# The last expert block and the closing stage of a two-layer decoder trunk, rearranged on one Trainium2 core

## The chip, the core and the metric

The kernel is one program on one NeuronCore of a Trainium2 chip. The core has a matrix engine (TensorE, PE in the profile; its weight loads are PEld), a vector engine (VectorE, DVE), an activation engine (ScalarE, ACT), a general engine (GpSimd, POOL) and SyncE (SP), which here only issues transfers. Each engine runs its own list of instructions in order and waits on semaphores for the others. The metric is the device time of one execution in microseconds. The kernel before took 1839.54 us, the median of three runs (1837.26 to 1840.51).

## What is computed

The reference runs two layers of a decoder trunk on 264 tokens (256 of a prompt, 8 samples). Layer 1 ends in a mixture of experts, then a gated per-layer input, then the final norm:

```
x = x + sum over experts e of gates[:, e] * (silu(hn @ w_g[e]) * (hn @ w_u[e])) @ w_down[e]
gate = sigmoid(rms_norm(x, norm_ple_g[1]) @ w_ple_gate[1])
x = x + gate * (p[1] @ w_ple[1])
y = rms_norm(x, norm_final_g)            # y_prompt: 256 rows, y_sample: 8 rows, 1024 wide
```

The model width is 1024, an expert is 3584 wide, and each token uses 2 of 8 experts.

## The kernel before, in words

Everything is held transposed: `x` is 8 tiles of 128 features by 264 tokens. Weights come as chunks of 128 x 2048 floats. SyncE loads a chunk into `raw` (6 slots), ScalarE rounds it into `whi` (L780), and VectorE puts the remainder into `wlo` (L1233); both have 3 slots. TensorE multiplies in three products, high by high, high by low and low by high, so every operand has a high and a low part. The order on each engine is written out by hand; there is no scheduler. A cast of chunk c on ScalarE waits until TensorE has begun chunk c-2 (`chunk_begun`), which frees the slot, and the casts are issued two chunks ahead (`AHEAD`).

An expert is worked on for 128 gathered tokens in seven turns of six chunks: four `up` chunks (L1557 to L1561, banks 2 and 3 of PSUM), and two `down` chunks (L1575 to L1579), which add the product of the turn before into banks 0 and 1. `product` (L1122) makes `aam`, `turn` (L1587) transposes it on TensorE into bank 4, `hi` (L698, ScalarE) and `lo` (L1126, VectorE) split it into `actT_h` and `actT_l`. After the last group of the last expert there is no further `up` chunk, so `turn`, `hi`, `lo` and the last `down` follow one after another:

```
            turn(last * 7 + 6)
            pe.wait_ge(aTl_done, last * 7 + 7)
            down(b + 4, last * 7 + 6, False, True)
            pe.wait_ge(yl_done, last * 2 + 2)
            scatter(last, range(KT), (5, 6, 2, 3, 4))
```

Then `outputs` scales the result and splits it into `yh` (L704) and `yl` (L1110), in two halves of 512 columns. `scatter` (L1596, L1597) brings it back to the tokens, one of 8 tiles at a time, and VectorE adds each to `x` (L1117). A single semaphore step `moe_done` follows all eight. Only then do `split_x` (L786 on ScalarE to `xh`, L1239 on VectorE to `xl`), the squares of the norm (L491 to L494 on GpSimd for tiles 0 to 4, `more_squares` L1253 to L1257 on VectorE for tiles 5 to 7) and the gate product begin.

The gate product is four chunks of two tiles, 24 matmuls a tile (L1703 to L1707). Tile p is written to bank p modulo 3 (`RING`), and `free` waits until VectorE has taken tile p-3 (`take`, L1274). `take` multiplies by `rstd`, which comes from the column sums (`stat`, L1733 and L1734, run on TensorE after the first chunk), a square root on ScalarE (L795) and a reciprocal with one Newton step on VectorE. `add` (L979, L981) completes two tiles of `x`. The end is the final norm: TensorE turns `x` back while scaling it (L1899), with its own column sums (L1894), ScalarE writes the left half (L911) and VectorE the right half (L1461) of three token tiles, and SyncE sends eight transfers (L466 to L469), in the order of the halves.

## Time and profile before

| quantity | value |
|---|---|
| median of three runs | 1839.54 us |
| the profiled execution, its own time | 1839.91 us |
| its span | 1837.9 us |
| TensorE busy, matmul | 1779.7 us, 97% of the span |
| VectorE busy | 1433.2 us, 78% |
| ScalarE busy | 1070.3 us, 58% |
| GpSimd busy | 143.0 us, 8% |
| mean granted clock of TensorE | 0.983 |

The span goes from the first to the last record of the profiled execution; 2.0 us of its own time lie outside it. The shares are averages over stages with different limits. The change touches only what runs from 1766 us to the end of the span, some 70 of 1838 us. So the rows below are of that stretch; times in them are microseconds from the start of the span.

### The profile page before, as it was taken

The page shows a single profiled execution, that of the slowest core. Times are in us where ns is not written, and L with a number is a line of the kernel's source. Part 1 is how long each engine was busy: PE and PEld are TensorE (multiplying, and loading weights), DVE is VectorE, ACT ScalarE, POOL GpSimd, SP SyncE. Part 2 cuts the span into 40 slices and gives each one's busy share as a digit, 9 for nine tenths or more (in the row PEclk, how much of TensorE's full clock was granted, in tenths as well). Part 3 has the DMA queues.
Part 4 walks back from the last instruction along what each step waited for, and adds up shares of the span by engine and source line. Part 5 has one row for each costly group of instructions (what it writes and reads, how often), then busy time and mean ns, then how long its engine had stood idle before and what let it go on. Part 6 is the DMA issues. An engine that isn't in the chain of part 4 may idle for free.

```text
span 1837.9 us, 27954 instructions
## 1 busy us (share of the span) xinstructions
PE 1779.7 (97%) x10609; PEld 1574.4 (86%) x10609; DVE 1433.2 (78%) x1317; ACT 1070.3 (58%) x869; POOL 143.0 (8%) x153
## 2 busy tenths in 40 slices
PE   5999999999989999899999999999999999999987
PEld 5989999999989899778888888888888888888866
DVE  5774776556687746588898988988988989989885
ACT  3324544334543345377777776777777677767763
POOL 3101220000231022200000000000000000000002
PEclk9999999999999999899999999999999999999998
DMA  9555455655655544299999999999999999999950
GB/s 298 186 163 155 145 178 168 197 184 160 206 161 173 160 144 155 87 331 366 340 348 364 341 359 339 361 357 331 357 368 329 358 351 347 355 342 360 366 213 24
DMA packets 278305, 483.70 MB, mean 263 GB/s; under 512 B 7952, under 2 KB 126944, under 8 KB 278236
## 3 DMA queue, kind: packets, MB, share of 16 engines
q1 hardware_dynamic: 275159, 473.06, 74.2%
q0 software_dynamic: 2880, 9.56, 1.9%
q8 instruction: 49, 0.80, 0.2%
q10 hardware_dynamic: 196, 0.11, 0.0%
q14 instruction: 21, 0.16, 0.0%
HBM read 476.83 MB, written 5.87 MB: 263 GB/s over the span
## 4 chain that ended last, share of the span: by engine, by line
PE 88%; DVE 7%; ACT 2%; issue 1%; DMA 1%; POOL 0%; SPq 0%; DVEq 0%; ACTq 0%; POOLq 0%
PE PS L1557 11%; PE PS L1561 11%; PE PS L1560 11%; PE PS L1703 10%; PE PS L1706 10%; PE PS L1707 10%; PE PS L1575 6%; PE PS L1578 6%; PE PS L1579 6%; DVE wlo L1233 3%; ACT whi L780 1%; PE PS L1537 1%; PE PS L1587 1%; PE PS L1798 1%; DMA raw<-in_w_in 1%
## 5 line engine op out<-in xcount | busy, mean ns | idle before, releaser
L1233 DVE TENSOR_TENSOR wlo<-raw,whi 128x2048 fp32r<-128x2048 f32 x450 | 1037.1, 2308 | 250.7 <-ACT whi L780 245.0
L780 ACT ACTIVATE whi<-raw 128x2048 fp32r<-128x2048 f32 x450 | 862.3, 1918 | 416.3 <-PE PS L1703 194.3
L1703 PE MATMUL PS<-xh,whi 128*128 128x264 f32 x1280 | 375.4, 293 | 20.2 <-DVE xl L1239 16.7
L1706 PE MATMUL PS<-xl,whi 128*128 128x264 f32 x1280 | 370.1, 289 | 0.0
L1707 PE MATMUL PS<-xh,wlo 128*128 128x264 f32 x1280 | 369.7, 289 | 0.0
L1557 PE MATMUL PS<-whi,xh 128*128 128x512 f32 x896 | 354.2, 395 | 1.0 <-DVE wlo L1233 0.9
L1561 PE MATMUL PS<-whi,xl 128*128 128x512 f32 x896 | 350.4, 391 | 0.0
L1560 PE MATMUL PS<-wlo,xh 128*128 128x512 f32 x896 | 349.2, 390 | 0.0
L1703 PEld LDWEIGHTS PS<-xh,whi 128*128 128x128 f32 x1280 | 248.7, 194 | 22.5 <-issue 8.3
L1706 PEld LDWEIGHTS PS<-xl,whi 128*128 128x128 f32 x1280 | 249.1, 195 | 0.3
L1707 PEld LDWEIGHTS PS<-xh,wlo 128*128 128x128 f32 x1280 | 247.6, 193 | 0.0
L1561 PEld LDWEIGHTS PS<-whi,xl 128*128 128x128 f32 x896 | 168.3, 188 | 36.7
L1557 PEld LDWEIGHTS PS<-whi,xh 128*128 128x128 f32 x896 | 168.3, 188 | 35.3 <-issue 1.3
L1560 PEld LDWEIGHTS PS<-wlo,xh 128*128 128x128 f32 x896 | 168.5, 188 | 33.2
L1575 PE MATMUL PS<-whi,fr 128*128 128x512 f32 x448 | 178.4, 398 | 2.1 <-DVE fr L1126 2.1
L1578 PE MATMUL PS<-wlo,fr 128*128 128x512 f32 x448 | 177.0, 395 | 0.0
L1579 PE MATMUL PS<-whi,fr 128*128 128x512 f32 x448 | 176.8, 395 | 0.0
L1703 PE MATMUL PS<-fr,whi 128*128 128x264 f32 x480 | 137.5, 286 | 3.1 <-DVE z L1407 2.0
L1707 PE MATMUL PS<-fr,wlo 128*128 128x264 f32 x480 | 136.3, 284 | 0.0
L1706 PE MATMUL PS<-fr,whi 128*128 128x264 f32 x480 | 136.0, 283 | 0.0
L491 POOL TENSOR_TENSOR sacc<-x 128x264 f32<-128x264 f32 x7 | 4.8, 681 | 1296.1 <-DVEq L1211 1032.6
L1575 PEld LDWEIGHTS PS<-whi,fr 128*128 128x128 f32 x448 | 84.1, 188 | 21.9 <-DVE wlo L1233 2.3
(263 smaller groups left out, 1700.1 us busy)
## 6 DMA issues: line engine op xcount, KB each, us to landing
raw<-in_w_exp_gu SPq DMA_DIRECT2D x224, 1024.0 KB, 5.8
raw<-in_w_exp_down SPq DMA_DIRECT2D x112, 1024.0 KB, 5.6
raw<-in_w_in SPq DMA_DIRECT2D x44, 1024.0 KB, 5.2
raw<-in_w_dense_gu SPq DMA_DIRECT2D x28, 1024.0 KB, 5.1
raw<-in_w_dense_down SPq DMA_DIRECT2D x16, 896.0 KB, 5.2
raw<-in_w_o SPq DMA_DIRECT2D x8, 1024.0 KB, 5.1
raw<-in_w_ple_gate SPq DMA_DIRECT2D x8, 1024.0 KB, 5.2
scr<-in_state_ret POOLq DMA_DIRECT2D x8, 512.0 KB, 4.8
```

Of the source, the lines that this page charges most:

```text
L780: nc.scalar.activation(whi[:, c % CAST, :], raw[:, c % RAW, :], ACT.Copy).then_inc(hi_done, 1)
L1233: v.tensor_tensor(wlo[:, c % CAST, :], raw[:, c % RAW, :], whi[:, c % CAST, :].bitcast(F32), ALU.subtract).then_inc(lo_done, 1)
L1537: ins = mm(PS[:, 5 + h, :], sel[:, i, :], tok[:, i, 512 * h:512 * h + 512], start=n == 0 and i == 0, stop=n == 1 and i == 2)
L1557: ins = mm(PS[:, bank, :], gh[:, 128 * kk:128 * kk + 128], wh, start=kk == 0, stop=False)
L1560: mm(PS[:, bank, :], gh[:, 128 * kk:128 * kk + 128], wl, start=False, stop=False)
L1561: ins = mm(PS[:, bank, :], gl[:, 128 * kk:128 * kk + 128], wh, start=False, stop=kk == 7)
L1575: ins = mm(PS[:, h, :], ah, wh, start=first and kk == 0, stop=False)
L1578: mm(PS[:, h, :], ah, wl, start=False, stop=False)
L1579: ins = mm(PS[:, h, :], al, wh, start=False, stop=last and kk == 3)
L1703: ins = mm(out, wh, ah, start=first, stop=False)
L1706: mm(out, wh, al, start=False, stop=False)
L1707: return mm(out, wl, ah, start=False, stop=last)
```

## The change

Five things are rewritten, all after the last `up` chunk of the last expert.

1. In the last group of the last expert (`tail`), the `down` chunk pair is taken apart into two calls of `down_chunk`, and `turn(m)` stands between them. VectorE makes the product before the cast that stood ahead of it. `hi` and `lo` are done in halves of 256 columns: the first half before the last cast of the group, the second after it.
2. The last `down` waits for each half by itself, and its second chunk is ordered by output half, so that a new semaphore `y_left` tells of the left half after 6 of 12 matmuls. The scatter starts on four tiles when the left half is split.
3. The scatter uses five banks by a table. `moe_done` steps once for each tile added to `x`, and splitting of a tile follows the addition of the next. `more_squares` comes after all eight splits.
4. The first two tiles of the gate product are worked on together, six matmuls for each tile of `x`. The eight tiles use seven banks (`PG_BANK`, bank 3 is kept for `stat`), so the only waits on `tile_taken` are those of tiles 6 and 7. `stat(5)` is run after the third tile instead of the second.
5. The eight output transfers become four: two on SyncE, one on GpSimd, one on ScalarE.

```diff
+        LAST_BANK = (5, 6, 2, 3, 4, 5, 6, 2)
+        PG_BANK = (0, 1, 2, 4, 5, 6, 1, 2)
...
             if norm == 5:
-                return moe_done, 1
+                return moe_done, j + 1
...
-            for i in range(3):
-                for hf, half in enumerate((out_left, out_right)):
...
-            sp.wait_ge(out_sent, 128)
+            for i in (0, 2):
+                sp.wait_ge(out_left, i + 1)
+                sp.wait_ge(out_right, i + 1)
+                n = min(TT, SEQ - TT * i)
+                sp.dma_start(O["y_prompt"][0, TT * i:TT * i + n, :], xtok[0:n, i, :]).then_inc(out_sent, 16)
+            sp.wait_ge(out_sent, 48)
...
             squares(6)
+            pool.wait_ge(out_left, 2)
+            pool.wait_ge(out_right, 2)
+            pool.dma_start(O["y_prompt"][0, TT:2 * TT, :], xtok[:, 1, :]).then_inc(out_mid, 16)
+            pool.wait_ge(out_mid, 16)
...
+            act.wait_ge(out_left, 3)
+            act.wait_ge(out_right, 3)
+            act.dma_start(O["y_sample"][:, 0, :], xtok[SEQ - 2 * TT:TT, 2, :]).then_inc(out_sent, 16)
...
# ScalarE, after the last item
-            hi(last * 7 + 6)
+            act.wait_ge(chunk_begun, RAW * (last * 7 + 6) + b + 5)
+            hi_half(last * 7 + 6, 1)
             for s in range(2):
                 cast(b + 4 + s + AHEAD, last * 7 + 6)
-            outputs(last)
+            for i in range(2):
+                act.wait_ge(*((y_ready, last + 1) if i else (y_left, 1)))
+                nc.scalar.activation(yh[:, 512 * i:512 * i + 512], PS[:, i, :], ACT.Copy,
+                                     scale=sgate[:, 0:1]).then_inc(yh_done, 1)
...
# VectorE, after the last item
-            lo(last * 7 + 6)
+            lo_half(last * 7 + 6, 1)
             for s in range(2):
                 cast(b + 4 + s + AHEAD, last * 7 + 6)
             outputs(last)
-            scattered(last, range(KT), (5, 6, 2, 3, 4))
-            dve.wait_ge(scat_taken, last * 8 + 8)
-            dve.nop().then_inc(moe_done, 1)
             for j in range(KT):
-                split_x(40, 5, j)
-                if j == 4:
-                    more_squares()
+                dve.wait_ge(scat_ready, last * 8 + j + 1)
+                v.tensor_tensor(x[:, j, :], PS[:, LAST_BANK[j], 0:T], x[:, j, :], ALU.add).then_inc(moe_done, 1)
+                if j > 0:
+                    split_x(40, 5, j - 1)
+            split_x(40, 5, 7)
+            dve.wait_ge(moe_done, KT)
+            more_squares()
...
# TensorE, after the last item
-            turn(last * 7 + 6)
-            pe.wait_ge(aTl_done, last * 7 + 7)
-            down(b + 4, last * 7 + 6, False, True)
+            for s in range(2):
+                pe.wait_ge(aTl_done, last * 7 + 7 + s)
+                down_chunk(b + 4, last * 7 + 6, s, False, True, halves=s == 1)
+            pe.wait_ge(yl_done, last * 2 + 1)
+            scatter(last, range(4), True)
             pe.wait_ge(yl_done, last * 2 + 2)
-            scatter(last, range(KT), (5, 6, 2, 3, 4))
-            pe.wait_ge(moe_done, 1)
-            ple_pe(pe, chunk, stat, 1, n * (NE * MOE_TURNS))
+            scatter(last, range(4, 8), True)
+
+            t, turns = TB[1]["pg"], n * (NE * MOE_TURNS)
+            ready(CB[1]["pg"], turns)
+            wide = CB[1]["pg"] % CAST
+            for k in range(KT):
+                pe.wait_ge(xl_ready, 40 + k + 1)
+                for i in range(2):
+                    at = 256 * k + 128 * i
+                    ins = three(PS[:, bank_of(t + i), 0:T], whi[:, wide, at:at + 128], wlo[:, wide, at:at + 128],
+                                xht[:, k, :], xlt[:, k, :], k == 0, k == 7, k == 0 and i == 0)
+                    if k == 7:
+                        ins.then_inc(tile_ready, 1)
+            for i in range(1, 4):
+                c = CB[1]["pg"] + i
+                ready(c, turns)
+                for h in range(2):
+                    j = 2 * i + h
+                    if j >= 6:
+                        pe.wait_ge(tile_taken, t + j - 4)
...
+                    if j == 2:
+                        stat(5)
```

In the list of TensorE the end of the last group read as follows before. L1575 to L1579 are the `down` matmuls, L1587 is `turn`, whose two rows are its four transposes.

```order
L1578 MATMUL PS<-wlo,fr 128x512
L1579 MATMUL PS<-whi,fr 128x512
L1585 REGISTER_ALU
L1587 MATMUL PS<-con,z 128x128 [waits aa_done]
L1587 MATMUL PS<-con,z 128x128 x3
L1693 ISA [waits aTl_done]
L1575 MATMUL PS<-whi,fr 128x512 [waits lo_done]
```

In the changed kernel it reads so; L1609 to L1613 are the `down` matmuls of the second chunk of the same group, L1627 is `turn`.

```order
L1612 MATMUL PS<-wlo,fr 128x512
L1613 MATMUL PS<-whi,fr 128x512
L1625 REGISTER_ALU
L1627 MATMUL PS<-con,z 128x128 [waits aa_done]
L1627 MATMUL PS<-con,z 128x128 x3
L1768 REGISTER_ALU
L1609 MATMUL PS<-whi,fr 128x512 [waits lo_done]
```

The transposes have moved 12 matmuls up, and what follows them is no longer a wait for `aTl_done`, but the second chunk of the same `down`.

On VectorE, the stretch from the last additions to `x` (L1117) through the splits (L1239) and squares (L1253 to L1257) to the next cast (L1233) was this before:

```order
L1117 TENSOR_TENSOR x<-PS,x 128x264 [waits scat_ready]
L1239 SCALAR_TENSOR_TENSOR xl<-x,vec,xh 128x264 [waits scat_taken,xh_ready]
L1239 SCALAR_TENSOR_TENSOR xl<-x,vec,xh 128x264 [waits xh_ready] x4
L1253 TENSOR_TENSOR nwt<-x 128x264
L1256 TENSOR_TENSOR sq_root<-x 128x264
L1257 TENSOR_TENSOR nwt<-nwt,sq_root 128x264 [waits dve_chain]
L1256 TENSOR_TENSOR sq_root<-x 128x264 [waits dve_chain]
L1257 TENSOR_TENSOR nwt<-nwt,sq_root 128x264 [waits dve_chain]
L1239 SCALAR_TENSOR_TENSOR xl<-x,vec,xh 128x264 [waits xh_ready] x3
L1232 ISA
L1233 TENSOR_TENSOR wlo<-raw,whi 128x2048 [waits hi_done]
```

In the changed kernel additions (L1244) and splits (L1273) alternate, of which the last ones and what follows are these; L1287 to L1291 are the squares, L1267 is the cast.

```order
L1244 TENSOR_TENSOR x<-PS,x 128x264 [waits scat_ready]
L1273 SCALAR_TENSOR_TENSOR xl<-x,vec,xh 128x264 [waits xh_ready]
L1243 REGISTER_ALU
L1244 TENSOR_TENSOR x<-PS,x 128x264 [waits scat_ready]
L1273 SCALAR_TENSOR_TENSOR xl<-x,vec,xh 128x264 [waits xh_ready] x2
L1287 TENSOR_TENSOR nwt<-x 128x264 [waits moe_done]
L1290 TENSOR_TENSOR sq_root<-x 128x264
L1291 TENSOR_TENSOR nwt<-nwt,sq_root 128x264 [waits dve_chain]
L1290 TENSOR_TENSOR sq_root<-x 128x264 [waits dve_chain]
L1291 TENSOR_TENSOR nwt<-nwt,sq_root 128x264 [waits dve_chain]
L1266 ISA
```

The squares have moved behind the last three splits, and no split waits for all eight additions any more.

## Rows read from the trace of the kernel before

**Rows 1.** The timeline from the last group: start, length, engine, line, operation, [idle <- releaser].

```profile
1763.18 4.67 DVE L1233 TENSOR_TENSOR wlo<-raw,whi 128x2048 fp32r<-128x2048 f32 x2 [0.66 <-ACT whi L780]
...
1771.16 2.28 DVE L1233 TENSOR_TENSOR wlo<-raw,whi 128x2048 fp32r<-128x2048 f32 x1
...
1771.50 0.60 PE L1587 MATMUL PS<-con,z 128*128 128x128 f32 x4
...
1774.18 0.49 PE L1575 MATMUL PS<-whi,fr 128*128 128x512 f32 x1 [2.08 <-DVE fr L1126]
```

**Rows 2.** The timeline from the last cast before the outputs to the scatter.

```profile
1779.46 2.29 DVE L1233 TENSOR_TENSOR wlo<-raw,whi 128x2048 fp32r<-128x2048 f32 x1 [0.52 <-ACT whi L780]
...
1780.08 1.26 ACT L704 ACTIVATE xh<-PS,sgate 128x512 fp32r<-128x512 f32 x2 [0.65 <-PE PS L1579]
...
1781.67 1.40 DVE L1110 SCALAR_TENSOR_TENSOR xl<-PS,sgate,xh 128x512 fp32r<-128x512 f32 x2
...
1783.13 0.39 PE L1596 MATMUL PS<-pl,xh 128*128 128x264 f32 x1 [3.09 <-DVE xl L1110]
```

**Rows 3.** The timeline from the additions to the last splits.

```profile
1783.68 3.01 DVE L1117 TENSOR_TENSOR x<-PS,x 128x264 f32<-128x264 f32 x8 [0.61 <-PE PS L1597]
...
1786.89 0.62 POOL L491 TENSOR_TENSOR sacc<-x 128x264 f32<-128x264 f32 x1 [1032.57 <-DVEq L1211]
...
1787.33 3.83 DVE L1239 SCALAR_TENSOR_TENSOR xl<-x,vec,xh 128x264 fp32r<-128x264 f32 x5 [0.64 <-ACT xh L786]
...
1793.39 0.81 POOL L494 TENSOR_TENSOR sacc<-sacc,sq 128x264 f32<-128x264 f32 x1
...
1794.88 1.29 DVE L1239 SCALAR_TENSOR_TENSOR xl<-x,vec,xh 128x264 fp32r<-128x264 f32 x3
1795.42 0.59 PE L1703 MATMUL PS<-xh,whi 128*128 128x264 f32 x1 [3.17 <-DVE xl L1239]
```

**Rows 4.** Stretches: PE, PEld, DVE, ACT, POOL busy (x), PEclk, DMA share, GB/s.

```profile
1796.00:1800.00 4.00, 4.00 (x21) 4.00 (x20) 2.37 (x2) 0.00 (x0) 0.00 (x0) 0.50 0.00 0
...
1808.00:1812.00 4.00, 4.00 (x34) 4.00 (x34) 3.90 (x7) 2.30 (x4) 0.43 (x1) 1.00 0.02 4
```

**Rows 5.** The chain that ended last, a piece at half clock: start, length, what.

```profile
1798.20 0.22 PE PS L1707
```

**Rows 6.** The timeline from the column sums to the takes.

```profile
1802.13 0.61 PE L1733 MATMUL PS<-nwt,con 128*128 128x264 f32 x2
...
1807.31 0.77 DVE L1274 TENSOR_TENSOR z<-PS,rstd 128x264 f32<-128x264 f32 x2
1807.80 0.39 PE L1703 MATMUL PS<-xh,whi 128*128 128x264 f32 x1 [1.71 <-DVE z L1274]
...
1808.00 2.28 DVE L1233 TENSOR_TENSOR wlo<-raw,whi 128x2048 fp32r<-128x2048 f32 x1
...
1812.71 0.43 DVE L1274 TENSOR_TENSOR z<-PS,rstd 128x264 f32<-128x264 f32 x1
```

**Rows 7.** The timeline beside GpSimd's squares, then to the final matmuls.

```profile
1813.53 0.75 POOL L494 TENSOR_TENSOR sacc<-sacc,sq 128x264 f32<-128x264 f32 x1
...
1813.90 0.43 DVE L1274 TENSOR_TENSOR z<-PS,rstd 128x264 f32<-128x264 f32 x1 [0.75 <-PE PS L1707]
...
1822.67 0.43 DVE L1274 TENSOR_TENSOR z<-PS,rstd 128x264 f32<-128x264 f32 x1 [0.49 <-PE PS L1707]
...
1823.39 4.13 PE L1899 MATMUL PS<-scr,x 128*88 128x128 f32 x36 [0.83 <-DVE z L1274]
```

**Rows 8.** The timeline of the last outputs and their transfers.

```profile
1830.35 2.06 DVE L1461 TENSOR_SCALAR z<-PS,frs 88x512 f32<-88x512 f32 x3 [0.22 <-PE PS L1899]
1831.05 1.78 SPq L466 DMA_DIRECT2D out_y_prompt<-z  x4
...
1835.11 0.33 SPq L469 DMA_DIRECT2D out_y_sample<-z  x1
```

**Rows 9.** SyncE's waits: engine, line, releaser: us in total, times, longest.

```profile
SPq L148 <- DMA out_y_sample<-z: 2.0, 1, 2.0
```

**Rows 10.** Transfers: queue, count, KB each, median us from issue to landing.

```profile
out_ret_prompt<-scr POOLq DMA_DIRECT2D x2, 256.0 KB, 3.4
...
out_conv_sample<-scr POOLq DMA_DIRECT2D x2, 32.0 KB, 4.6
```

104 lines of the change are left out of this document (67 added, 37 removed).

## The prediction, made before the changed kernel had been run

> **What bounds the kernel now.** I read the page's shares first, then the chain that ended last, the waits and the timeline after 1766 us, then the granted clock by stretches. TensorE is busy for 97% of the span, so time can go only where TensorE stands still, where its clock is low, or after its last matmul. Ahead of 1766 us nothing is edited. Behind it stand four gaps. TensorE waits 2.08 us for the product's low part [rows 1]. It waits 3.09 us for the outputs' low part [rows 2]. It waits 3.17 us for the sixth split, because VectorE does five operations of squares ahead of it, and GpSimd runs beside [rows 3]. It waits 1.71 us for a free bank until `rstd` is there [rows 6]. The clock is a fifth loss: the stretch from 1796 to 1800 us has 0.50 (1.2 GHz), and a matmul takes 0.22 us of the chain there; from 1808 us the clock is 1.00 (2.4 GHz) [rows 4, 5]. At 2.4 GHz five tiles take from 1807.80 to about 1822.67 us, 2.97 us a tile or 0.124 us for each of its 24 matmuls [rows 6, 7]. After the last result, at 1830.35 + 2.06 = 1832.41 us, SyncE is still issuing until 1835.44 us and waits 2.0 us for the landing [rows 8, 9].
>
> The sum is made against the profiled execution, 1839.91 us, which lies 0.37 us above the median of the runs shown.
>
> **Step 1, the product between the chunks: -2.1 us.** The four transposes cost TensorE the same at either place (0.60 us) [rows 1]. They now lie ahead of 12 matmuls that need nothing of them. What could be late next? VectorE is free at 1767.85 us [rows 1], makes the product (0.7 us, as the half output of 512 columns), and the cast behind it ends near 1770.9 us. The first low half, half a tile, is done near 1771.3 us. TensorE needs it at 1774.18 - 2.08 = 1772.1 us. The last cast of the group starts when TensorE has begun the delayed chunk and ScalarE has split a half and cast, near 1771.9 us, ends at 1774.2 us, and the second low half at 1774.6 us; TensorE needs it at 1774.9 us. So the cover is 0.3 us, and if it fails, some 0.5 us comes back.
>
> **Step 2, outputs and scatter by halves: -0.7 us.** The first half of the outputs cannot start when TensorE gives it, since the cast of the second gate chunk stands ahead of it on VectorE. That cast ended at 1781.75 us and moves with step 1 to 1779.65 us. One low half takes 1.40 / 2 = 0.70 us [rows 2], so the scatter starts at 1780.35 us instead of 1783.13 us. Together 2.8 us, of which 2.1 are step 1.
>
> **Step 3, tile by tile up to the column sums: -4.4 us.** An addition reads PSUM and takes 0.38 us (3.01 / 8). A split takes 0.77 us beside GpSimd's squares (3.83 / 5), and 0.43 us without them (1.29 / 3) [rows 3]. The additions will run beside GpSimd too. The nearest row is a `take`, which also reads PSUM and takes 0.43 us while GpSimd works [rows 7], so I let them be unslowed. First addition near 1781.0 us (0.55 us behind the first scatter matmul, as before [rows 2, 3]); GpSimd starts near 1781.4 us and needs 7.3 us (1786.89 to 1794.20 us [rows 3]). Two additions, six pairs of split and addition at 1.17 us, and two fast splits end near 1789.9 us. A tile of `x` gives TensorE six matmuls, 0.74 us, less than the 1.17 us in which VectorE delivers it. So at 2.4 GHz TensorE ends the first two tiles near 1791.0 us. At 1.2 GHz it needs 1.32 us for six, 10.6 us from 1783.7 us, when the last scatter has found its bank: 1794.3 us. The third tile takes 2.97 us, so the column sums start at 1794.0 us, or with everything at 1.2 GHz at 1799.6 us. The squares of VectorE, at most the 3.8 us between its fifth and sixth split of before, end by 1793.7 us and are hidden behind that tile; without the third tile ahead of `stat` they would cost up to 2.7 us. I take 1794.9 us, one short stretch at 1.2 GHz. Before it was 1802.13 us [rows 6]: 7.2 us earlier, 2.8 of them already counted.
>
> **Step 4, seven banks: -4.2 us.** From the column sums to the first take it is 5.18 us, to the cast 5.87 us, and to the fourth take 10.58 us [rows 6], all in VectorE's own order, which does not change. A take with a pair of `add` is 12.71 - 10.28 = 2.4 to 2.5 us [rows 6]. So the fourth take is followed by take and `add` twice, and by two lone takes of 0.4 us: the eighth take stands at 10.58 + 2 x (0.37 + 2.51) = 16.3 us, and the final matmuls 0.72 us later [rows 7], at 17.1 us. TensorE, no longer held by banks, needs at most 1.2 us for the sums (two like the row of 0.61 us) and five tiles of 2.97 us, then the same 0.72 us: 16.8 us. VectorE bounds it by 0.3 us. Before it was 1823.39 - 1802.13 = 21.3 us [rows 6, 7]. The final matmuls start near 1812.0 us, 11.4 us earlier. Up to the last result nothing else is edited.
>
> **Step 5, four transfers: -2.0 us.** Before, the last landing is 1835.44 + 2.0 = 1837.4 us in the old count [rows 8, 9]. On SyncE the last transfer now is issued at 1832.4 us in 0.4 us (1.78 / 4) and lands 2.0 us later: 1834.9 us, 2.5 us earlier. On ScalarE it is the same. GpSimd's transfer starts when the second of three tiles is ready (1830.35 + 2 x 0.69 = 1831.7 us), and its like landed in 3.4 to 4.6 us [rows 10]: 1835.1 to 1836.3 us, so 1.1 to 2.3 us earlier. The lower bound's transfer is nearer in size (256 KB against 352 KB), and the higher ran beside other traffic; I take 3.7 us. The Trainium skill ("DMA: Bandwidth & Descriptors", Issuing engines are not separate DMA queues) says that starting transfers from several engines saves only the sequencer time of the issue, usually small beside the transfer. By that rule step 5 would give little. Here the issues alone cover 1831.05 to 1835.44 us [rows 8].
>
> Sum: 2.1 + 0.7 + 4.4 + 4.2 + 2.0 = 13.4 us. 1839.91 - 13.4 = 1826.5 us, and with the median 0.37 us lower 1826.1 us.
>
> **The rivals.**
>
> A, the forecast, 1824.6 to 1828: 58%.
>
> B, the clock takes part of it back. Before, it was low after the gaps of 2.08 and 3.09 us and came back only behind an unbroken run of matmuls that began at 1795.42 us [rows 1 to 4]. Now one gap of some 2.5 us is left, but for 10 us TensorE works 0.74 us of each 1.17. Against it: at 1.2 GHz the same work fills TensorE, and unbroken work brought the clock back. If it is low up to the sums, they start at 1799.6 us instead of 1794.9: 4.7 us, 1830.8 us. Half of that is as likely, 1828.5 us. 22%. The Trainium skill ("TensorE: Matmul & The Clock Gate", What's actually happening) says that low is the default and that activity releases it, which speaks for the return as soon as TensorE is filled.
>
> C, the transfers give nothing (GpSimd's is slow to land), 1828.1 us: 9%. For it: 4.6 us for 32 KB [rows 10].
>
> D, better: the splits are not slowed, so a pair takes 0.81 us; the splits end 2.2 us earlier and TensorE near 1790.2 us; with that the final matmuls gain 1.7 us, and 0.5 us in the transfers: 1823.9 us. 7%. Against it stands the 0.77 us of five splits in a row [rows 3].
>
> E, slower: the clock stays at 1.2 GHz through the gate tiles. A tile costs 24 x 0.22 = 5.3 us there, 2.3 more. With the sums at 1799.6 us, TensorE instead of VectorE bounds the rest, 9.0 us of the gain are left, and each slow tile takes 2.3: from four slow tiles behind the sums on the kernel is slower. With all five and a slow final stage (7 us more) it is 1849 us. 3%. Against it: those matmuls are unbroken, and such a run had 1.00 [rows 4].
>
> F, the change does not do what it says: tile 6 waits for the second take, if the sums are late, and the ring's wait is back, 1.7 us and a tile: 1830.4 us. 1%; the first two takes come 5.9 us behind the sums, tile 6 8.9 us.
>
> **How the numbers follow.** What a measurement of this kernel can tell from no change is about 0.2%, 3.7 us. A, B, C, D and F are all more than that below 1839.54 us; a part of B that is worse than its price, 2%, falls within. Faster 95%, same 2%, slower 3%. The range goes from D with a run at the favourable end of the spread before (1837.26 against 1839.54 us) to the full price of B: 1822.8 to 1831.0 us.
>
> **What would show it.** Step 1: no idle time of TensorE between `turn` and the last `down`. Step 2: the scatter near 1780.4 us, idle 2.5 us. Step 3: splits at 0.8 us while GpSimd works, the column sums at 1794 to 1796 us, no gap of 3 us. Step 4: no wait of the gate matmuls for VectorE's takes, the final matmuls 17 us behind the sums. Step 5: the last landing 3 us behind the last result, by GpSimd's transfer. I am wrong if the clock is low for more than about 10 us after 1780 us, if the additions are slowed to 0.8 us as well (3 us), or if GpSimd's transfer lands later than 4.6 us behind its issue.

## The result, and the profile after

The changed kernel took 1832.73 us, the median of 20 runs (1827.49 to 1837.73), against 1839.17 us for the kernel before beside it (20 runs, 1836.92 to 1846.62). The ratio is 0.9957, with a 95% interval of 0.9947 to 0.9967: 6.4 us less by the medians, 6.1 to 9.7 us by the interval. It is faster, as forecast, but by about half of the 13.4 us, and 1832.73 us lies above the range of 1822.8 to 1831.0 us.

The profiled execution took 1833.42 us, with a span of 1831.2 us and a mean granted clock of 0.982. Before it was 1839.91 us, 1837.9 us and 0.983. To compare the two traces, all times are now counted from an anchor: 0.23 us behind the start of the last `up` product, where the `down` products of the last group begin and the edited stretch starts. It lies at 1765.90 us before and at 1768.91 us after. Every instruction ahead of it is the same, so its 3.0 us are no work of the change.

| us from the anchor | before | forecast | after |
|---|---|---|---|
| scatter starts (steps 1, 2) | 17.23 | -2.8 | 14.23 (-3.0) |
| scatter to column sums (step 3) | 19.0 | -4.4 | 12.3 (-6.7) |
| sums to final matmuls (step 4) | 21.3 | -4.2 | 18.3 (-2.9) |
| final matmuls to last result | 9.0 | 0 | 10.7 (+1.7) |
| last result to the end (step 5) | 5.5 | -2.0 | 6.7 (+1.2) |
| whole closing stretch | 72.0 | -13.4 | 62.3 (-9.7) |

The timeline of the changed kernel, steps 1 and 2 (start, length, engine, line, operation, idle time and releaser):

```profile
1768.68 0.40 PE L1593 MATMUL PS<-whi,xl 128*128 128x512 f32 x1
...
1771.71 0.60 PE L1627 MATMUL PS<-con,z 128*128 128x128 f32 x4
...
1772.07 0.48 PE L1609 MATMUL PS<-whi,fr 128*128 128x512 f32 x1
...
1772.35 0.39 ACT L712 ACTIVATE fr<-PS 128x256 fp32r<-128x256 f32 x1 [1.08 <-PE PS L1627]
...
1773.64 0.42 DVE L1170 TENSOR_TENSOR fr<-PS,fr 128x256 fp32r<-128x256 f32 x1
...
1782.34 1.41 DVE L1133 SCALAR_TENSOR_TENSOR xl<-PS,sgate,xh 128x512 fp32r<-128x512 f32 x2
1783.14 0.39 PE L1638 MATMUL PS<-pl,xh 128*128 128x264 f32 x1 [2.44 <-DVE xl L1133]
```

The transposes (L1627) now stand between the two `down` chunks, and the first `down` product behind them has no idle time; the 2.08 us of [rows 1] are gone. The last `down` does not wait either: its chunks begin at 1774.95 and 1777.75 us, and the low halves that they need were done at 1774.06 and 1777.21 us. The scatter starts behind the first low half and waits 2.44 us instead of the 3.09 us of [rows 2].

Step 3, VectorE and, at the end, the column sums:

```profile
1785.90 0.42 DVE L1244 TENSOR_TENSOR x<-PS,x 128x264 f32<-128x264 f32 x1
1786.24 0.64 DVE L1273 SCALAR_TENSOR_TENSOR xl<-x,vec,xh 128x264 fp32r<-128x264 f32 x1
...
1786.80 0.42 DVE L1244 TENSOR_TENSOR x<-PS,x 128x264 f32<-128x264 f32 x1
1787.14 0.51 DVE L1273 SCALAR_TENSOR_TENSOR xl<-x,vec,xh 128x264 fp32r<-128x264 f32 x1
...
1789.60 1.42 DVE L1273 SCALAR_TENSOR_TENSOR xl<-x,vec,xh 128x264 fp32r<-128x264 f32 x2
...
1795.46 0.61 PE L1808 MATMUL PS<-nwt,con 128*128 128x264 f32 x2
```

and its stretches from the scatter on:

```profile
1782.00:1786.00 4.00, 2.85 (x15) 2.86 (x16) 3.76 (x9) 1.34 (x3) 1.57 (x3) 0.73 0.00 0
1786.00:1790.00 4.00, 4.00 (x30) 4.00 (x29) 4.00 (x10) 2.46 (x6) 3.64 (x5) 0.84 0.01 2
1790.00:1794.00 4.00, 4.00 (x35) 4.00 (x34) 3.87 (x8) 3.32 (x3) 1.53 (x2) 1.00 0.00 0
```

One of these stretches in the kernel before:

```profile
1790.00:1794.00 4.00, 2.24 (x9) 1.71 (x8) 3.93 (x6) 3.22 (x3) 3.63 (x5) 0.50 0.00 0
```

An addition and a split alternate every 0.8 to 0.9 us. The alternating splits take 0.49 to 0.64 us, not the 0.77 us of [rows 3]; the last two, back to back, take 0.71 us each. Before, TensorE waited twice in this stage, 1.75 us for the first split and 3.17 us for the sixth; now it waits for nothing from the first scatter matmul to the sums, so its own matmuls bound the stage. Its clock (third number from the right) was low for 17 us before (1784.2 to 1801.2 us), and for 3.4 us in the changed kernel (1783.8 to 1787.2 us).

Step 4, the end of the gate stage, VectorE and GpSimd, then TensorE's final matmuls:

```profile
1806.04 0.77 DVE L1308 TENSOR_TENSOR z<-PS,rstd 128x264 f32<-128x264 f32 x2
...
1809.34 0.77 DVE L1308 TENSOR_TENSOR z<-PS,rstd 128x264 f32<-128x264 f32 x2
1810.03 0.89 DVE L1002 TENSOR_TENSOR z<-z 128x264 f32<-128x264 f32 x1
...
1810.71 0.81 POOL L499 TENSOR_TENSOR sacc<-sacc,sq 128x264 f32<-128x264 f32 x1
...
1810.95 0.85 DVE L1004 TENSOR_TENSOR x<-x,z 128x264 f32<-128x264 f32 x1
...
1813.09 0.43 DVE L1308 TENSOR_TENSOR z<-PS,rstd 128x264 f32<-128x264 f32 x1
...
1813.78 5.80 PE L1974 MATMUL PS<-scr,x 128*88 128x128 f32 x36 [2.76 <-DVE z L1308]
```

The fourth take is at 10.58 us behind the sums, exactly as in [rows 6]. From there to the eighth it is 7.05 us, where 5.76 us were forecast. Some operations of `add` take 0.74 to 0.89 us instead of 0.43 us, beside GpSimd's squares, and TensorE stands idle for 2.76 us ahead of the final matmuls. Those 36 matmuls then take 5.80 us; before they took 4.13 us [rows 7]. The stretches of the changed kernel show their clock (PE, PEld, DVE, ACT and POOL busy, then the granted clock, DMA share, GB/s):

```profile
1812.00:1813.00 1.00, 0.00 (x0) 0.00 (x0) 0.96 (x2) 0.00 (x0) 0.92 (x2) 1.00 0.00 0
...
1814.00:1815.00 1.00, 1.00 (x9) 1.00 (x8) 0.97 (x2) 1.00 (x1) 0.92 (x2) 0.78 0.00 0
...
1816.00:1817.00 1.00, 1.00 (x7) 1.00 (x6) 0.85 (x3) 0.00 (x0) 0.00 (x0) 0.50 0.00 0
...
1818.00:1819.00 1.00, 1.00 (x11) 1.00 (x11) 0.00 (x0) 0.00 (x0) 0.00 (x0) 1.00 0.00 0
```

TensorE was idle from 1811.0 to 1813.8 us, and behind that its clock fell from 1.00 (2.4 GHz) to 0.50 (1.2 GHz): 7 matmuls in a microsecond instead of 11. Before, this stage ran at 1.00 throughout.

Step 5, the results and their transfers in the changed kernel, and SyncE's last waits:

```profile
1822.41 2.06 DVE L1495 TENSOR_SCALAR z<-PS,frs 88x512 f32<-88x512 f32 x3 [0.22 <-PE PS L1974]
...
1823.24 1.65 SPq L474 DMA_DIRECT2D out_y_prompt<-z  x2
...
1824.43 0.59 POOL L587 DMA_DIRECT2D out_y_prompt<-z  x1 [9.12 <-ACT z L931]
1824.56 0.56 ACTq L935 DMA_DIRECT2D out_y_sample<-z  x1
...
SPq L148 <- DMA out_y_sample<-z: 4.7, 1, 4.7
```

The issues are over at 1825.1 us, 0.7 us behind the last result, where [rows 8] has 3.0 us. But the wait for the landing is 4.7 us instead of the 2.0 us of [rows 9]. The stretches show the bytes, first of the kernel before:

```profile
1831.00:1832.00 1.00, 0.00 (x0) 0.00 (x0) 1.00 (x3) 1.00 (x3) 0.00 (x0) 1.00 0.08 23
1832.00:1833.00 1.00, 0.00 (x0) 0.00 (x0) 0.42 (x1) 0.17 (x1) 0.00 (x0) 1.00 0.69 199
...
1834.00:1835.00 1.00, 0.00 (x0) 0.00 (x0) 0.00 (x0) 0.00 (x0) 0.00 (x0) 1.00 0.89 279
...
1836.00:1837.00 1.00, 0.00 (x0) 0.00 (x0) 0.00 (x0) 0.00 (x0) 0.00 (x0) 0.50 0.42 139
```

and of the changed kernel:

```profile
1823.00:1824.00 1.00, 0.00 (x0) 0.00 (x0) 1.00 (x3) 1.00 (x3) 0.00 (x0) 1.00 0.00 0
1824.00:1825.00 1.00, 0.00 (x0) 0.00 (x0) 0.47 (x1) 0.23 (x1) 0.57 (x1) 0.90 0.71 156
...
1827.00:1828.00 1.00, 0.00 (x0) 0.00 (x0) 0.00 (x0) 0.00 (x0) 0.00 (x0) 0.50 0.87 246
1828.00:1829.00 1.00, 0.00 (x0) 0.00 (x0) 0.00 (x0) 0.00 (x0) 0.00 (x0) 0.50 0.56 188
1829.00:1830.00 1.00, 0.00 (x0) 0.00 (x0) 0.00 (x0) 0.00 (x0) 0.00 (x0) 0.50 0.05 20
```

Both need more than 5 us for the same 1.08 MB, at 140 to 280 GB/s in the full stretches. Read in stretches of 0.1 us, the first bytes move 0.6 us ahead of the last result before (1832.41 us) and 0.5 us ahead of it in the changed kernel (1824.47 us). The last bytes move 4.7 us behind it before and 5.0 us in the changed kernel, and the span ends 0.8 us behind the last byte before, but 1.7 us behind it in the changed kernel.

### The profile page after: what moved, and what is told of

The parts are those of the page before. It is cut to its first block, busy times and chain, and to the rows that moved or that the text cites. A ratio compares the mean times of both kernels' runs of the same rounds, so it can differ in the third digit from the quotient of the medians.

```text
span 1831.2 us, 27955 instructions
## 1 busy us (share of the span) xinstructions
PE 1777.9 (97%) x10609; PEld 1573.5 (86%) x10609; DVE 1433.3 (78%) x1318; ACT 1071.1 (58%) x870; POOL 143.8 (8%) x154
## 4 chain that ended last, share of the span: by engine, by line
PE 88%; DVE 7%; ACT 2%; issue 1%; DMA 1%; POOL 0%; SPq 0%; DVEq 0%; POOLq 0%; ACTq 0%
PE PS L1589 11%; PE PS L1593 11%; PE PS L1592 11%; PE PS L1778 10%; PE PS L1781 10%; PE PS L1782 10%; PE PS L1609 6%; PE PS L1612 6%; PE PS L1613 6%; DVE wlo L1267 3%; PE PS L1569 1%; ACT whi L800 1%; PE PS L1627 1%; PE PS L1873 1%; PE PS L1899 1%
## 5 line engine op out<-in xcount | busy, mean ns | idle before, releaser
L1267 DVE TENSOR_TENSOR wlo<-raw,whi 128x2048 fp32r<-128x2048 f32 x450 | 1037.7, 2309 | 248.1 <-ACT whi L800 242.5
L1609 PE MATMUL PS<-whi,fr 128*128 128x512 f32 x448 | 178.3, 398 | 0.0
L1613 PE MATMUL PS<-whi,fr 128*128 128x512 f32 x448 | 176.7, 394 | 0.0
L1613 PEld LDWEIGHTS PS<-whi,fr 128*128 128x128 f32 x448 | 84.0, 187 | 20.6
```

What stands on the lines that cost most here:

```text
L1267: v.tensor_tensor(wlo[:, c % CAST, :], raw[:, c % RAW, :], whi[:, c % CAST, :].bitcast(F32), ALU.subtract).then_inc(lo_done, 1)
L1609: ins = mm(PS[:, h, :], ah, wh, start=first and kk == 0, stop=False)
L1613: ins = mm(PS[:, h, :], al, wh, start=False, stop=last and kk == 3)
```

## The experiments

The measure in each is the profile, stage by stage from the anchor, since there two executions of one kernel agree to 0.3 us. Run times are given where several runs were made.

### The kernels once more, and what lies ahead of the anchor

No edit, on other chips: the kernel before, and the changed kernel twice.

> The kernel before, run again unchanged, to see what differs between two profiles of one kernel. Theory C (clock): the stretch ahead of the last down group has the same instructions in both kernels, so its length differs between profiles only by where the granted clock is low; it moves by up to 3 or 4 us between two profiles of the same kernel, and the run times follow their mean clock. The closing stretch, from the first matmul of the last group's down (1765.90 us of the first profile) to the end of the span, was 72.0 us; C expects 70 to 74. Rival U: the changed kernel is slower ahead of the change for a reason of its own; then this profile again reaches that matmul within 1 us of 1765.9.

> The changed kernel, run again unchanged. Its first profile reached the first matmul of the last group's down at 1768.92 us, 3.0 us later than the kernel before, and needed 62.3 us from there to the end. Theory C: the 3.0 us are clock and change sign or size here; the closing stretch is 61 to 66 us, longer where the clock is low for longer in it. Rival U: the matmul stands again within 1 us of 1768.9.

> The changed kernel once more, to stand beside the next run on the same chip. Tail 62.3 us. What lies ahead of the anchor is the same instructions as before and varied from 1762.9 to 1773.6 us over the profiles so far, so the medians of six runs each can still miss a difference of 4 us in the tail; if they show it, ratio to before 0.9945 to 0.9965.

| run | anchor | scatter | sums | final matmuls | last result | whole stretch |
|---|---|---|---|---|---|---|
| before | 1765.90 | 17.23 | 36.23 | 57.49 | 66.51 | 72.0 |
| before again | 1770.79 | 17.23 | 36.24 | 57.48 | 66.51 | 71.8 |
| after | 1768.91 | 14.23 | 26.55 | 44.87 | 55.56 | 62.3 |
| after again | 1767.56 | 14.24 | 26.56 | 44.88 | 55.57 | 62.3 |
| after, third | 1765.25 | 14.22 | 26.53 | 44.84 | 55.54 | 62.2 |

The closing stretch is the same in every execution to 0.2 us, and the gain in it is 9.7 us. The anchor moves by 5 us between two executions of one kernel; over all profiles of this study it lay between 1762.9 and 1773.6 us. Rival U of these expectations would have it within 1 us of its first place: it moved by 4.9 us in the kernel before, and by 1.4 and 3.7 us in the changed kernel. The run times follow the mean granted clock: of 68 runs of the kernel before from these experiments, the 18 with 0.984 took 1838.1 us in the mean, and the 14 with 0.981 took 1843.5 us. So the run times spread: the kernel before beside itself took 1841.43 us (12 runs) and 1841.21 us (17 runs), ratio 0.9997 (0.9986 to 1.0008). The changed kernel took 1829.26 us (5 runs; ratio 0.9933, 0.9917 to 0.9949) and 1831.87 us (12 runs; 0.9953, 0.9937 to 0.9969). Over all runs of the study the mean is 1840.81 us before (89 runs) and 1832.20 us after (37 runs): 8.6 us less, with a standard error of 0.6 us.

That is 1.1 us less than the 9.7 us of the stretch. If each run's closing stretch is taken off, as its profile has it, 1766.9 us are left for the kernel before (89 runs) and 1767.6 us for the changed kernel and its variants (74 runs): 0.7 us more, with a standard error of 0.5 us. So most of what the first medians lack (6.4 us instead of 9.7) is a low draw. A cost of the change ahead of the anchor is not shown, and one of a microsecond or so is not excluded.

### Step 2 alone undone

```diff
-                act.wait_ge(*((y_ready, last + 1) if i else (y_left, 1)))
+                act.wait_ge(y_ready, last + 1)
...
-                down_chunk(b + 4, last * 7 + 6, s, False, True, halves=s == 1)
-            pe.wait_ge(yl_done, last * 2 + 1)
+                down_chunk(b + 4, last * 7 + 6, s, False, True, halves=False)
+            pe.wait_ge(yl_done, last * 2 + 2)
```

> The changed kernel with step 2 alone undone: the last down products keep the order of before, both output conversions wait for all of them, and the scatter's first four tiles wait for all eight. By the prediction's sizes (product between the chunks -2.1, halves -0.7) the scatter starts at 14.23 + 0.7 = 14.9 us behind the anchor, against 14.23 in the changed kernel and 17.23 before, and the tail is 63.0 us. Rival: the extra 0.2 us that steps 1 and 2 gave together beyond the forecast (3.0 against 2.8) belongs to the halves, 15.1 us or later; or the halves hide nothing (the low parts bound) and the scatter stays at 14.2-14.4.

The scatter started at 14.88 us, 0.65 us later, and the stretch took 62.9 us. The wait is back at what [rows 2] shows:

```profile
1778.71 0.59 PE L1638 MATMUL PS<-pl,xh 128*128 128x264 f32 x1 [3.10 <-DVE xl L1133]
```

So the halves are worth 0.65 us, and what is left of the 3.0 us, 2.35 us, is step 1: forecast 0.7 and 2.1.

### Step 3: additions and splits not interleaved

```diff
             for j in range(KT):
                 dve.wait_ge(scat_ready, last * 8 + j + 1)
                 v.tensor_tensor(x[:, j, :], PS[:, LAST_BANK[j], 0:T], x[:, j, :], ALU.add).then_inc(moe_done, 1)
-                if j > 0:
-                    split_x(40, 5, j - 1)
-            split_x(40, 5, 7)
             dve.wait_ge(moe_done, KT)
-            more_squares()
+            for j in range(KT):
+                split_x(40, 5, j)
+                if j == 4:
+                    more_squares()
```

> The changed kernel with VectorE's order of step 3 put back: all eight additions, then the splits, with the squares between the fifth and the sixth; the additions still step their semaphore one by one. From the first scatter matmul to the column sums it was 19.0 us before and 12.3 us in the changed kernel. The theory: the gain of step 3 is this order; 14.5 to 17.5 us, with an idle time of TensorE of some 3 us ahead of the sixth split. Rival: the gain came from the third tile ahead of the sums and the finer semaphore; then it stays within 1 us of 12.3.

The sums came at 30.45 us instead of 26.55 us, and the stretch took 66.2 us. TensorE's waits of this kernel, from the anchor on (us in total, times, longest), show the loss:

```profile
PE PS L1778 <- DVE xl L1273: 3.2, 2, 1.7
```

The two waits are 1.71 and 1.50 us. Interleaving is worth 3.9 of the 6.7 us of step 3. The other 2.8 us come with the rest of step 3 (a semaphore step for each addition, two tiles built up together, a third one ahead of the sums) and with the clock; these were not taken apart. An estimate of the clock's part: before, from 1795.42 us to 1801.2 us some 26 matmuls ran at 0.22 us instead of 0.12 us, which is 2.6 us.

### Step 4: the ring of three banks back

```diff
-                    if j >= 6:
-                        pe.wait_ge(tile_taken, t + j - 4)
+                    if j >= 3:
+                        pe.wait_ge(tile_taken, t + j - 2)
```

> The changed kernel with the wait of the ring put back: the gate tile j from the fourth on waits until VectorE has taken tile j-3, as before. It is step 4 undone alone. Column sums to the final matmuls took 21.3 us in the kernel before and 18.3 us in the changed one. The theory of the prediction (banks): 21 to 21.5 us again, TensorE idle 1.7 us and more behind the sums, and VectorE idle between takes. Rival (VectorE's pairs alone set it): it stays at 18.3 to 19 us.

```profile
PE PS L1778 <- DVE z L1308: 4.6, 1, 4.6
...
PE PS L1974 <- DVE z L1308: 0.8, 1, 0.8
```

These are TensorE's waits: 4.6 us at the fourth tile, behind which the clock was low for 3.4 us, then only 0.8 us ahead of the final matmuls. These started 22.6 us behind the sums instead of 18.3 us, so with what the clock took the banks are worth 4.3 us (the 2.9 us of step 4 are counted against the kernel before, with 21.3 us). But the last result followed them after 9.02 us, not 10.69 us, at the upper level of the clock. The stretch took 65.0 us, 2.7 us longer: of the 4.3 us, 1.7 us go back in the next stage. With seven banks TensorE's wait ahead of a tile becomes a wait ahead of the final matmuls, and behind that the clock falls.

### Is the idle time the cause of the slow final stage?

Six matmuls with no use, in the changed kernel's gap:

```diff
+            for i in range(6):
+                mm(PS[:, 7, 0:264], ones, gdiag[:, 0:3, :].rearrange("p k c -> p (k c)")[:, 0:264], start=True, stop=True)
             pe.wait_ge(tile_taken, TB[1]["pg"] + 8)
```

> The changed kernel with six more matmuls (all-ones by the gain tiles, 128x264, about 0.44 us each by the column sums' row, so about 2.6 us) written to bank 7, which is free then, between the last gate product and the first final matmul; their results are overwritten. They fill most of the 2.76 us that TensorE idled there. Theory (the clock fell because TensorE had stood idle ahead of the final matmuls): no stretch at the lower level after the last gate product, the 36 final matmuls take 4.1 us instead of 5.80, final matmuls to last result 9.0 us instead of 10.69, tail 60.6 us instead of 62.3. Rival (the final stage is slow for its own operands or for the neighbours' reads, or the clock falls whatever TensorE does there): 5.8 us and 10.7 us as before, tail 62.3 or more.

TensorE's timeline (the six in two passes each):

```profile
1805.34 2.83 PE L1963 MATMUL PS<-scr,con 128*128 128x264 f32 x12
1808.06 4.17 PE L1976 MATMUL PS<-scr,x 128*88 128x128 f32 x36
```

The gap is filled, the 36 matmuls take 4.17 us, the last result follows after 9.06 us, and the stretch takes 60.6 us, as expected. VectorE's operations were slowed as in the changed kernel. Of the 1.7 us, 1.6 are the final stage at the upper level of the clock, and the rest is an earlier start. So the slow stage was the clock's, and that followed from TensorE's idle time.

### Is GpSimd the cause of the idle time?

The changed kernel with one operation of 8 columns on GpSimd in place of its eleven; it leaves tiles 0 to 5 out of the final norm but for these columns:

```diff
-            squares(6)
+            pool.wait_ge(*x_at(6, 0))
+            pool.tensor_tensor(sq[:, 0:8], x[:, 0, 0:8], x[:, 0, 0:8], ALU.mult).then_inc(sq_ready, 1)
+            pool.wait_ge(sq_ready, 7)
```

> The changed kernel without GpSimd's squares of the final norm (tiles 0 to 5 of x are left out of it but for 8 columns). Between the fourth take and the eighth, two pairs of add and what stands between cost VectorE 7.05 us (1806.04 to 1813.09), where the prediction had 5.8. Theory S (slowed by GpSimd): without GpSimd beside it each of the slowed operations falls from 0.75 to 0.9 to 0.43 us; the column sums to the final matmuls fall from 18.3 to 16.8 us or less, TensorE's idle time ahead of them from 2.8 to 1.3 us or less, and the clock may stay at 1.00 in the final stage, whose 10.7 us then fall to 9.0. Rival (chain of waits between ScalarE and VectorE): unchanged, 18.3 us.

VectorE's takes and additions took 0.42 to 0.43 us each. The final matmuls started 16.4 us behind the sums, the clock stayed at its upper level (9.02 us to the last result), and the stretch took 58.8 us, 3.5 us less. GpSimd's squares cost 1.9 us through VectorE and 1.7 us through the clock.

### Both last gate products first

```diff
                 take(t["pg"] + 2 * i, zt[:, 8 + 2 * i, :], rstd[:, :])
+                if last and i == 3:
+                    take(t["pg"] + 7, zt[:, 15, :], rstd[:, :])
                 if i > 0:
                     add(i - 1)
-                take(t["pg"] + 2 * i + 1, zt[:, 9 + 2 * i, :], rstd[:, :])
+                if not (last and i == 3):
+                    take(t["pg"] + 2 * i + 1, zt[:, 9 + 2 * i, :], rstd[:, :])
```

> The changed kernel with VectorE's eighth take moved ahead of the third pair of add. The final matmuls wait for that take alone, and their first four tiles of x are ready. Theory V (VectorE's order is the bound behind the sums): the final matmuls start 16.3 to 16.8 us behind the sums instead of 18.3, TensorE's idle time ahead of them falls from 2.8 to under 1.3 us, the clock stays at 1.00 there, and the last result comes 1.5 to 3.5 us earlier, less if the last squares become the bound. Rival T (TensorE's tiles are the bound): 18.3 us, unchanged.

The final matmuls started 16.3 us behind the sums, 2.0 us earlier. But the last additions and squares came later: TensorE waited 1.63 us for the last square, the clock fell there instead, and the last result followed after 13.06 us. The stretch took 62.7 us, 0.4 us longer. A start 2 us earlier was worth nothing, since the last additions had become the bound.

### The output transfers

The eight transfers of the kernel before, and then four transfers with the middle tile on ScalarE's queue instead of GpSimd's:

> The changed kernel with only its output transfers put back to the eight of before, all on SyncE. The four transfers ended 6.8 us after the last result where the eight had ended 5.5 us after theirs. Theory P (payload and GpSimd's end): 1.08 MB need 5 us however they are cut, and the eight start sooner, by the first half; the time from last result to end falls back to 5.3 to 5.7 us, 1.1 to 1.5 us faster than the changed kernel. Rival I (issue): the eight issues of SyncE bound the end as the prediction had it; then this is 1 to 2 us slower than the changed kernel.

> The changed kernel with the transfer of the middle token tile issued by ScalarE instead of GpSimd, ahead of its own. Theory G: of the 1.3 us that the end grew by, the part behind the last packet belongs to GpSimd's transfer and its end of program; packets end as before near 4.6 us behind the last result, and the end comes 5.4 to 5.9 us behind it (6.8 with GpSimd). Rival P alone: payload is all, the end stays at 6.5 us or more.

With eight transfers the end comes 5.29 us behind the last result, with four 6.73 us, and with four and none of them on GpSimd's queue 6.06 us (5.4 to 5.9 expected). The run times hardly tell it: 1830.37 us for the eight (5 runs, ratio 0.9935, 0.9920 to 0.9950) and 1833.98 us for ScalarE's (6 runs, 0.9951, 0.9933 to 0.9968), with 1829.26 us for the changed kernel beside them. The traces, in stretches of 0.1 us, show where the end goes (us from the last result):

| transfers | first byte | last byte | end of the span | last byte to end |
|---|---|---|---|---|
| eight, SyncE | -0.6 | 4.5 | 5.29 | 0.8 |
| four, one on GpSimd | -0.5 | 5.0 | 6.73 | 1.7 |
| four, that one on ScalarE | -0.5 | 5.3 | 6.06 | 0.8 |

So of the 1.4 us that cutting eight to four costs, only 0.1 us is a later start. 0.4 us are bytes that take longer, and why is not taken apart. 0.9 us lie behind the last byte, and they go with GpSimd's queue: without its transfer they are gone, though the bytes then end 0.3 us later, so that 0.7 us are won. Then, half the bytes in the same four transfers:

```diff
-                sp.dma_start(O["y_prompt"][0, TT * i:TT * i + n, :], xtok[0:n, i, :]).then_inc(out_sent, 16)
+                sp.dma_start(O["y_prompt"][0, TT * i:TT * i + n, 0:512], xtok[0:n, i, 0:512]).then_inc(out_sent, 16)
```

and the same cut in the other two.

> The changed kernel with its four output transfers carrying the left 512 columns alone (540 KB instead of 1.08 MB); the right half of the result is computed but not written. Everything ahead of the transfers is as in the changed kernel. Theory (the bytes take about 5 us at 190 to 290 GB/s whichever way they are cut, so the end can't come closer by fewer transfers): with half the bytes the packets take about 2.5 us, and the end comes 4.0 to 4.7 us behind the last result instead of 6.73. Rival (a fixed time from issue to landing and the issues themselves bound, the bytes lie beside them): 6.2 us or more, as with all bytes.

The stretches of this run, the last result at 1828.95 us:

```profile
1828.00:1829.00 1.00, 0.00 (x0) 0.00 (x0) 0.95 (x2) 0.71 (x2) 0.09 (x1) 1.00 0.33 70
...
1830.00:1831.00 1.00, 0.00 (x0) 0.00 (x0) 0.00 (x0) 0.00 (x0) 0.00 (x0) 1.00 0.96 277
1831.00:1832.00 1.00, 0.00 (x0) 0.00 (x0) 0.00 (x0) 0.00 (x0) 0.00 (x0) 0.92 0.16 62
```

The end came 4.35 us behind the last result, 2.4 us earlier. The last byte moved 2.6 us behind it instead of 5.0 us, and the end was again 1.7 us behind the last byte. With the same four issues, half the bytes end 2.4 us sooner: the bytes bound it, not the issues.

### The squares on ScalarE, and what can be combined

ScalarE, which waited 2 to 3 us between its pairs, squares all eight tiles; GpSimd adds four times; VectorE's last two squares go; the sum over the tiles takes four parts instead of three:

```diff
+            def tile_squares(i):
+
+                for j in (2 * i, 2 * i + 1):
+                    act.wait_ge(x_ready, 8 * l + j + 1)
+                    nc.scalar.activation(zt[:, j, :], x[:, j, :], ACT.Square).then_inc(asq, 1)
...
-            squares(6)
+            pool.wait_ge(stat_ready, turn_of(6))
+            pool.wait_ge(asq, 2)
+            link(pool.tensor_tensor(sacc[:, :], zt[:, 0, :], zt[:, 1, :], ALU.add))
+            pool.wait_ge(asq, 4)
+            link(pool.tensor_tensor(sq[:, :], zt[:, 2, :], zt[:, 3, :], ALU.add))
+            link(pool.tensor_tensor(sacc[:, :], sacc[:, :], sq[:, :], ALU.add))
+            pool.wait_ge(asq, 6)
+            pool.tensor_tensor(sq[:, :], zt[:, 4, :], zt[:, 5, :], ALU.add).then_inc(sq_ready, 1)
+            pool.wait_ge(sq_ready, 7)
...
-                        for n, part in enumerate((sacc, nwt, sq_root)):
+                        for n, part in enumerate((sacc, sq, zt[:, 6, :], zt[:, 7, :])):
```

> The changed kernel with the squares of the final norm moved off GpSimd and VectorE: ScalarE squares all eight tiles into eight free tiles (it was idle 2 to 3 us between its pairs), GpSimd adds only four times, the last two squares of VectorE go, and TensorE sums four parts instead of three (12 small matmuls for 9, +0.5 us). Nothing of the computation is left out. Theory (GpSimd's squares beside VectorE's adds slow the last gate stage, and the idle time that this makes lets the clock fall): the slowed adds (0.74 to 0.89 us) return to 0.43 but for one or two beside the four additions, sums to final matmuls 16.4 to 16.9 us instead of 18.3, clock at the upper level, last result 9.2 to 9.6 us behind the final matmuls, tail 58.8 to 60.2 us instead of 62.3. Rival: ScalarE's squares slow VectorE in their turn, or GpSimd's four additions cost as much as its eleven operations: 18 us or more, tail 62 us.

```profile
1810.19 4.13 PE L1992 MATMUL PS<-scr,x 128*88 128x128 f32 x36 [1.36 <-DVE z L1328]
```

The final matmuls started 16.9 us behind the sums after 1.36 us of idle time, and ran at the upper level of the clock, in 4.13 us. The last result followed after 9.49 us, and the stretch took 59.8 us, 2.5 us less than the changed kernel's, with nothing left out.

With this, the last two products first and eight transfers:

> All that the runs before pointed to, and nothing left out of the computation: the changed kernel with the squares on ScalarE (as in the run before), the last two gate products multiplied out of their banks ahead of the additions, and the eight output transfers of the kernel before. From the parts: scatter 14.2, sums 26.6, final matmuls 16.1 to 16.4 behind the sums (TensorE's own products then bound it), last result 9.0 to 9.7 behind them, end 5.3 behind it: tail 57.0 to 58.0 us against 62.3 for the changed kernel and 72.0 before. Run time about 4.5 us below the changed kernel's median, 1827 to 1829 us, ratio to before 0.992 to 0.994. Rival: with both gate products first the last squares and additions bound, as in the run with these products first alone (13.06 us to the last result): tail 60 us or more.

TensorE's timeline in that run:

```profile
1810.58 4.13 PE L1992 MATMUL PS<-scr,x 128*88 128x128 f32 x36 [0.73 <-DVE z L1328]
1815.36 0.29 PE L1987 MATMUL PS<-con,sacc 128*88 128x1 f32 x2 [0.65 <-ACT z L658]
...
1817.69 2.84 PE L1992 MATMUL PS<-scr,x 128*88 128x128 f32 x12
```

The expected 57 to 58 us were missed: the stretch took 60.2 us. The final matmuls did start 16.3 us behind the sums, but TensorE then waited 0.65 us for ScalarE's last square. The clock was low from 1816.9 us on, the last twelve matmuls took 2.84 us instead of 1.52 us, and the last result came 12.12 us behind the start. The rival of that expectation was right: with the last products first, the last additions and squares bound it. Without that part, squares on ScalarE and eight transfers alone:

> The changed kernel with the squares on ScalarE and the eight output transfers of the kernel before, but the gate products in the changed kernel's order (the order with both last products first left TensorE waiting for the last squares, and the clock fell). Nothing of the computation is left out. From the parts: scatter 14.2, sums 26.6, final matmuls 16.9 behind them, last result 9.5 behind those, end 5.3: tail 58.3 us against 62.3 (changed kernel), 60.2 (combination before) and 72.0 (kernel before). Run time 4 us below the changed kernel's: ratio to before 0.991 to 0.995, tail decides. Rival: the pieces do not add up, because a wait in the final stage lets the clock fall again: tail 60 us or more.

> The kernel with the squares on ScalarE and eight transfers again, on the chip of the run before. Tail 58.2 us, as before to 0.2 us; if the run time follows the tail, it is 4 us below the changed kernel's median beside it and its ratio to before 0.992 to 0.994. Rival: the shorter closing stretch is given back ahead of the anchor (more clock falls there), and the medians are equal.

The stretch took 58.2 and 58.5 us (58.3 and 58.2 expected), the last result 9.50 us behind the final matmuls both times, the end 5.25 and 5.38 us behind it. Run times were 1829.37 us (6 runs, ratio 0.9936, 0.9920 to 0.9952) and 1828.23 us (6 runs, 0.9930, 0.9910 to 0.9950). Beside the second stood the changed kernel with 1831.87 us: 3.6 us between the medians, 4.1 us (later 3.7) between the stretches. The means of these two sets of runs differ by 4.5 us, with a standard error of 1.5 us; by the profiles the gain over the changed kernel is 3.7 to 4.1 us. Both runs beat the kernel before.

## Why the prediction was wrong, step by step

**Step 1, the product between the chunks: right.** 2.35 us measured, 2.1 forecast. TensorE does not wait behind the transposes; the second low half was ready 0.5 us ahead of need, where 0.3 us of cover were forecast.

**Step 2, halves: right.** 0.65 us measured, 0.7 forecast, and the idle time at the scatter is 2.44 us against 2.5.

**Step 3, tile by tile: too small.** 6.7 us instead of 4.4. The term that was mis-sized is the pair of addition and split, 1.17 us by the sum and 0.8 to 0.9 us measured. The split's 0.77 us came from five splits in a row beside GpSimd [rows 3]; where additions alternate with them, they took 0.49 to 0.64 us. The additions, taken as unslowed, were: 0.42 us. That is a part of rival D. With such pairs VectorE no longer bounds the stage: TensorE never waited, and began the third tile at 1792.55 us, 9.4 us behind the scatter's start, where 10.7 us were forecast. The other 0.9 us are the allowance for a stretch at 1.2 GHz (1794.9 instead of 1794.0 us). The low clock of 1783.8 to 1787.2 us lay for the most part in the scatter.

**Step 4, seven banks: too large.** 2.9 us instead of 4.2. Nothing waits for a bank any more, and VectorE bounds the stage, both as forecast. The term that was mis-sized is two takes with an `add` of two tiles: 0.37 + 2.51 = 2.88 us by the sum, and 3.30 us (1806.04 to 1809.34 us) and 3.75 us (to 1813.09 us) measured, 1.3 us more in all. It was read from [rows 6], where GpSimd's squares had only begun, and the sum has no term for GpSimd in this stage. The trace before already had one slowed operation of that `add`:

```profile
1811.94 0.74 DVE L981 TENSOR_TENSOR x<-x,z 128x264 f32<-128x264 f32 x1
```

The take beside GpSimd in [rows 7] took 0.43 us, but a take reads PSUM and one tile of SBUF. The operations of `add` read two tiles of SBUF, and of these some took 0.74 to 0.89 us, while takes stayed at 0.43 us; without GpSimd's squares all took 0.43 us. The Trainium skill ("SBUF — State Buffer", SBUF: two separate sides) says that VectorE and GpSimd share one pair of ports, and that an operation of VectorE with two inputs in SBUF and one of GpSimd that reads SBUF exclude each other: the one that starts first holds the ports. By that rule the trace agrees: only operations with two SBUF inputs were slowed, and the takes were not.

**The final stage: left out.** "Up to the last result nothing else is edited" was true, and the stage still grew by 1.7 us. This is the step that failed in kind. Rival B looked for the clock's price up to the sums, where [rows 4] had it. There the clock was low for 3.4 us only. (B also read the clock as low behind the gap of 2.08 us [rows 1]; it stayed at 1.00 up to 1784 us, and fell only behind the 3.09 us.) By the sum of step 4 TensorE would be done 16.1 us behind the sums and wait 1.0 us. VectorE's 1.3 us more, and TensorE done 0.5 us earlier, made it 2.76 us, and behind that the clock fell. The filled gap and the run without squares both gave the stage its 9.0 us back.

**Step 5, four transfers: wrong in sign.** -2.0 forecast, +1.2 us measured in the first pair of profiles and +1.4 us against the changed kernel with eight transfers. The sum priced the issues and a landing of 2.0 us [rows 8, 9] and took the bytes as free. The 2.0 us of [rows 9] was the landing of a transfer of 8 rows whose neighbours' bytes had gone during three microseconds of issues. The bytes take 5.1 to 5.8 us in all three ways of cutting them, so fewer issues could not bring the end nearer. GpSimd's transfer landed 5.4 us behind its issue, not 3.7 us, which is beyond the 4.6 us that the prediction had set as a sign of being wrong; [rows 10] had no row with other traffic of its own size beside it. And the end came 1.7 us behind the last byte instead of 0.8 us, for which the sum had no term; that goes with GpSimd's queue.

The Trainium skill ("DMA: Bandwidth & Descriptors", Issuing engines are not separate DMA queues) had been cited in the prediction and set aside by [rows 8]. By that rule the trace agrees: the queues of three engines ended the issuing 2.4 us earlier and brought the end no nearer. Rival C ("the transfers give nothing") named the step but not the loss.

**The sum.** 2.35 + 0.65 + 6.7 + 2.9 - 1.7 - 1.2 = 9.7 us instead of 13.4: steps 1 and 2 gave 0.2 and step 3 gave 2.3 more, and steps 4 and 5 and the final stage took 1.3 + 3.2 + 1.7 us of it away. 1839.54 - 9.7 = 1829.8 us would have lain in the range. Two things together put the median of 1832.73 us outside: the closing stretch gave 3.7 us less than forecast, and the stretch ahead of the anchor drew some 3 us on the slow side. Without either the median would have been inside, so that the range was missed is in part the draw; that the gain was mis-sized is not. For the draw I allowed 2.3 us, read from three runs, and only on the favourable side; profiles of one kernel differ there by 5 us, and medians of 5 and 20 runs of the changed kernel by 3.5 us.

## What to carry to other kernels

Where a wait is removed, follow the idle time to where it goes: off one matmul and ahead of another it still costs, and TensorE may pay for it again in clock. A duration beside another engine holds only for operations with the same sources (PSUM or SBUF). Price output transfers by their bytes first, then by what follows the last byte on the queue that sends it (here 0.8 us on SyncE's and ScalarE's, 1.7 us with a transfer on GpSimd's); fewer issues help only where the issues, not the bytes, end last.
